# Page numbers read into registers ahead of their transfers, and one matrix product less in the last level of an inverse

## What was changed

It has three parts.

1. In the last level of the RWKV inverse PE leaves out L849, and its signal comes behind L847. DVE leaves out the subtraction into `Mb` and counts two into `c_inverse` with the one into `MTb`. The other levels are as before. `Mb` isn't read after its last level.
2. A new function `pages_of` reads the 16 page numbers of a sequence into 16 registers. `keys_of` and `values_of` take them, so that both use one reading. On SP this is done ahead of the keys of 0, 1 and 2, ahead of the wait for the last memory block for 3, and behind the values of 3 for 4, 5 and 6 at once (48 numbers). ACT reads those of 7 ahead of its first exponentials.
3. The last pairs are shared out otherwise. SP issues keys of 4 and 5, then (behind `u_outmm` 1) values of 4 and 5, keys of 6, values of 6. ACT issues the keys of 7 within pair 1, behind `u_logits` 2, and the values of 7 within pair 2.

The core of the diff:

```diff
-                        nc.tensor.matmul(stream(3 * s + 1, s)[:, j, :], Yb[:, q, :], MTb[:, q, :], start=True, stop=True)
-                    for j, q in enumerate(range(4)[qs]):
-                        mm = nc.tensor.matmul(stream(3 * s + 2, s)[:, j, :], MTb[:, q, :], Yb[:, q, :], start=True, stop=True)
+                        mm = nc.tensor.matmul(stream(3 * s + 1, s)[:, j, :], Yb[:, q, :], MTb[:, q, :], start=True, stop=True)
+                    if l < levels - 1:
+                        for j, q in enumerate(range(4)[qs]):
+                            mm = nc.tensor.matmul(stream(3 * s + 2, s)[:, j, :], MTb[:, q, :], Yb[:, q, :], start=True, stop=True)
                     mm.then_inc(S("c_mm"), 1)
...
+                    last = l == levels - 1
+                    nc.vector.tensor_tensor(MTb[:, qs], MTb[:, qs], stream(3 * s + 1, s), ALU.subtract).then_inc(S("c_inverse"), 2 if last else 1)
+                    if not last:
+                        nc.vector.tensor_tensor(Mb[:, qs], Mb[:, qs], stream(3 * s + 2, s), ALU.subtract).then_inc(S("c_inverse"), 1)
...
             sp.wait_ge(S("d_stored"), 48)
-            keys_of(sp, 2)
-            values_of(sp, 2)
+            early = pages_of(sp, 2)
+            keys_of(sp, 2, early)
+            values_of(sp, 2, early)
             weights_in(sp, LD[1]["v"])
+            early = pages_of(sp, 3)
             sp.wait_ge(S("out_taken"), LD[1]["v"].o1)
-            keys_of(sp, 3)
+            keys_of(sp, 3, early)
             sp.wait_ge(S("p_masked"), 16 + CREDIT)
-            values_of(sp, 3)
-            for p in (2, 3):
-                sp.wait_ge(S("u_logits"), p - 1)
-                for i in range(2):
-                    keys_of(sp, 2 * p + i)
+            values_of(sp, 3, early)
+            late = {b: pages_of(sp, b) for b in (4, 5, 6)}
+            sp.wait_ge(S("u_logits"), 1)
+            keys_of(sp, 4, late[4])
+            keys_of(sp, 5, late[5])
+            sp.wait_ge(S("u_outmm"), 1)
+            values_of(sp, 4, late[4])
+            values_of(sp, 5, late[5])
+            sp.wait_ge(S("u_logits"), 2)
+            keys_of(sp, 6, late[6])
+            sp.wait_ge(S("u_outmm"), 2)
+            values_of(sp, 6, late[6])
...
+        def pages_of(eng, b):
+            return [page_of(eng, b, g) for g in range(NPG)]
...
+            last = pages_of(act, 7)
             exps(0)
...
-                if p in (1, 2):
-                    for i in range(2):
-                        values_of(act, 2 * p + 2 + i)
+                if p == 1:
+                    act.wait_ge(S("u_logits"), 2)
+                    keys_of(act, 7, last)
+                if p == 2:
+                    values_of(act, 7, last)
```

More of the change, by code:

```diff
@@ L923, in chunk_dve @@
                     dve.wait_ge(S("c_mm"), 2 * (5 * n + l) + (s - 1))
-                    nc.vector.tensor_tensor(MTb[:, qs], MTb[:, qs], stream(3 * s + 1, s), ALU.subtract).then_inc(S("c_inverse"), 1)
-                    nc.vector.tensor_tensor(Mb[:, qs], Mb[:, qs], stream(3 * s + 2, s), ALU.subtract).then_inc(S("c_inverse"), 1)
+                    last = l == levels - 1
+                    nc.vector.tensor_tensor(MTb[:, qs], MTb[:, qs], stream(3 * s + 1, s), ALU.subtract).then_inc(S("c_inverse"), 2 if last else 1)
+                    if not last:
+                        nc.vector.tensor_tensor(Mb[:, qs], Mb[:, qs], stream(3 * s + 2, s), ALU.subtract).then_inc(S("c_inverse"), 1)
             dve.wait_ge(S("c_w1mm"), n + 1)
@@ L1883, in pages_in @@
             sp.wait_ge(S("t_chunk"), 5 * NS)
-            keys_of(sp, 0)
-            values_of(sp, 0)
+            early = pages_of(sp, 0)
+            keys_of(sp, 0, early)
+            values_of(sp, 0, early)
             weights_round(sp, LD[1]["k"], 1)
-            keys_of(sp, 1)
-            values_of(sp, 1)
+            early = pages_of(sp, 1)
+            keys_of(sp, 1, early)
+            values_of(sp, 1, early)
             sp.wait_ge(S("d_stored"), 48)
-            keys_of(sp, 2)
-            values_of(sp, 2)
+            early = pages_of(sp, 2)
@@ L1902, in page_of @@
+            late = {b: pages_of(sp, b) for b in (4, 5, 6)}
[9 more added lines that the diff above has]
+            values_of(sp, 6, late[6])
         def page_of(eng, b, g):
             return eng.value_load(PT[0:1, b * NPG + g:b * NPG + g + 1], min_val=0, max_val=a["pool_k"].shape[0] - 1)
-        def keys_of(eng, b):
+        def pages_of(eng, b):
+            return [page_of(eng, b, g) for g in range(NPG)]
@@ L1906, in keys_of, with values_of @@
+        def keys_of(eng, b, pages=None):
+            pages = pages or pages_of(eng, b)
             for g in range(NPG):
                 eng.dma_start(KS[b % 4][:, g * PAGE:(g + 1) * PAGE],
-                              a["pool_k"][ds(page_of(eng, b, g), 1)].rearrange("o d n -> (o d) n")).then_inc(S(f"pages{b // 2 % 2}"), 16)
-        def values_of(eng, b):
+                              a["pool_k"][ds(pages[g], 1)].rearrange("o d n -> (o d) n")).then_inc(S(f"pages{b // 2 % 2}"), 16)
+        def values_of(eng, b, pages):
@@ L1911, in values_of @@
             for g in range(NPG):
                 eng.dma_start(VS[b % 4][:, g, :],
-                              a["pool_v"][ds(page_of(eng, b, g), 1)].rearrange("o n d -> (o n) d")).then_inc(S(f"pv{b // 2 % 2}"), 16)
+                              a["pool_v"][ds(pages[g], 1)].rearrange("o n d -> (o n) d")).then_inc(S(f"pv{b // 2 % 2}"), 16)
         def d_index_pool(pool):
```

## The program it belongs to

```python
def step(St, inp):
    r_t, w_t, k_t, v_t, kk_t, a_t = inp
    sa = jnp.einsum('bhij,bhj->bhi', St, kk_t)
    St = St * w_t[:, :, None, :] - sa[..., None] * (kk_t * a_t)[:, :, None, :] + v_t[..., None] * k_t[:, :, None, :]
    return St, jnp.einsum('bhij,bhj->bhi', St, r_t)
```

```python
def dsa_sample(q, k_new, v_new, qi, ki_new, wi, pool_k, pool_v, pool_ki, page_table):
    ki_past = pool_ki[page_table].reshape(B, past, D_I)
    ...
    score = indexer_scores(qi, wi, ki_all)
    _, idx = lax.top_k(score, topk)
    ...
    return gqa_attend(q, kg, vg, valid)
```

## The kernel as it stood

| | us |
|---|---|
| median of 3 runs | 2939.85 (2938.38 to 2940.04) |
| the profiled execution | 2946.3 |
| its span, first to last instruction | 2944.5 |
| PE busy | 2414.5 (82%) |
| DVE busy | 1228.7 (42%) |
| ACT busy | 593.5 (20%) |
| mean granted clock of TensorE | 0.872 of full speed |
| mean over the span, DMA | 71 GB/s |

### Profiler output for the unedited kernel

How to read it: one execution, slowest core, us unless ns; L and a number is a source line. 1 busy time by engine, 2 the same in 40 slices (tenths; PEclk the granted TensorE clock), 3 DMA queues, 4 the chain that set the end, 5 groups by cost and what they waited for, 6 DMA issues and landing times.

```text
span 2944.5 us, 40237 instructions
## 1 busy us (share of the span) xinstructions
PE 2414.5 (82%) x15546; PEld 2115.4 (72%) x15546; DVE 1228.7 (42%) x1659; ACT 593.5 (20%) x880; POOL 260.4 (9%) x206
## 2 busy tenths in 40 slices
PE   7965488886789899999999358865647989999997
PEld 7953477776777699999999222244426858999997
DVE  4326644447421443332232566197812224433322
ACT  3111111110200332222121221111112113222221
POOL 0000011110100011110100200000000101111000
PEclk9975798899899999999999655577768999999999
DMA  3210000000343322222211100122132531222221
GB/s 135 85 54 0 0 0 0 0 1 16 111 175 103 123 77 79 85 79 85 87 65 58 52 27 14 51 86 84 35 95 94 202 136 65 79 79 85 85 79 62
DMA packets 89994, 208.26 MB, mean 71 GB/s; under 512 B 11488, under 2 KB 51584, under 8 KB 84384
## 3 DMA queue, kind: packets, MB, share of 16 engines
q1 hardware_dynamic: 74688, 184.67, 18.5%
q0 software_dynamic: 2656, 15.86, 1.4%
q10 hardware_dynamic: 12544, 6.30, 0.7%
HBM read 198.11 MB, written 8.67 MB: 70 GB/s over the span
## 4 chain that ended last, share of the span: by engine, by line
PE 69%; DVE 15%; SPq 6%; issue 4%; ACT 2%; DMA 1%; ACTq 1%; DVEq 0%; POOL 0%; POOLq 0%
PE ps L375 34%; PE ps L1425 10%; PE ps L327 4%; SPq L1903 2%; PE ps L847 1%; PE ps L849 1%; PE ps L842 1%; DVE SC L1801 1%; SPq L1866 1%; DVE SC L1798 1%; PE ps L1179 1%; SPq L1907 1%; PE ps L1119 1%; SPq L1872 1%; PE ps L1161 1%
## 5 line engine op out<-in xcount | busy, mean ns | idle before, releaser
L375 PE MATMUL ps<-split 128*128 128x288 f32 x7632 | 1037.6, 299 | 65.6 <-DVE split L421 40.0
L375 PEld LDWEIGHTS ps<-split 128*128 128x128 f32 x7632 | 1033.6, 191 | 69.0 <-issue 63.7
L388 ACT ACTIVATE split<-ring 128x1024 fp32r<-128x1024 f32 (+1 forms) x191 | 212.0, 1113 | 929.8 <-PE ps L375 686.9
L394 DVE TENSOR_TENSOR split<-ring,split 128x1024 fp32r<-128x1024 f32 (+1 forms) x191 | 247.3, 1296 | 204.9 <-ACT split L388 204.9
L1425 PE MATMUL ps<-hidden_high,split 128*128 128x288 f32 x1408 | 248.5, 299 | 9.3 <-DVE split L394 9.3
L1425 PEld LDWEIGHTS ps<-hidden_high,split 128*128 128x128 f32 x1408 | 209.5, 191 | 9.7 <-issue 9.7
L1425 PE MATMUL ps<-hidden_low,split 128*128 128x288 f32 x704 | 152.8, 299 | 0.0
L327 PE MATMUL ps<-H,ring 128*128 128x288 f32 x512 | 125.0, 406 | 2.4 <-DVE H L336 2.4
L1409 POOL TENSOR_TENSOR PM<-PM,for_constants 128x576 f32<-128x576 f32 x44 | 81.3, 1848 | 496.5 <-ACT PM L1371 496.5
L327 PEld LDWEIGHTS ps<-H,ring 128*128 128x128 f32 x512 | 97.0, 190 | 29.6 <-issue 1.6
L1425 PEld LDWEIGHTS ps<-hidden_low,split 128*128 128x128 f32 x704 | 114.4, 191 | 0.0
(11 more groups left out here) (440 smaller groups left out, 2926.3 us busy)
## 6 DMA issues: line engine op xcount, KB each, us to landing
ring<-in_w_gu SPq DMA_DIRECT2D x88, 512.0 KB, 3.3
ring<-in_w_d SPq DMA_DIRECT2D x32, 704.0 KB, 4.0
PJ<-in_mk SPq DMA_DIRECT2D x12, 1024.0 KB, 7.4
PM<-in_mv SPq DMA_DIRECT2D x12, 1024.0 KB, 7.4
ring<-in_w_ein SPq DMA_DIRECT2D x22, 512.0 KB, 3.4
ring<-in_w_oin SPq DMA_DIRECT2D x17, 512.0 KB, 3.3
ring<-in_w_xk SPq DMA_DIRECT2D x16, 512.0 KB, 3.7
ring<-in_w_xv SPq DMA_DIRECT2D x16, 512.0 KB, 3.9
```

The source lines that it names most:

```text
L375: mm = nc.tensor.matmul(ps[:, 2 * (o % 2) + h, 0:HT], lhsT[:, c % 2, w], rhs[:, kt, h * HT:(h + 1) * HT], start=(kt == 0 and n == 0), stop ...
L388: nc.scalar.activation(g.w_parts[0][:, c % 2, :], ring[:, b % SLOTS, 0:g.kt * P], ACT.Copy).then_inc(S("w_high"), 1)
L394: nc.vector.tensor_tensor(wl[:, c % 2, :], ring[:, (g.g0 + c) % SLOTS, 0:g.kt * P], wh[:, c % 2, :], ALU.subtract)\
```

## On the chip

The kernel now needs 1.5% less time.

| | before | after |
|---|---|---|
| median of the runs, side by side on one chip | 2939.94 (2938.38 to 2941.6) | **2896.12** (2893.26 to 2898.23) |
| ratio, 95% interval | | 0.985 (0.9835 to 0.9864) |
| the profiled execution | 2946.3 | 2895.75 |
| its span | 2944.5 | 2893.9 |
| mean granted clock | 0.872 | 0.879 |

The change takes 43.8 us off the median. Between the two profiled executions it is 50.6. The forecast was 53.8 off, 2886. So the direction and the range held, and 10 us are to be explained, about a third of them by the terms of the sum.

A forecast was written before the change was run, and what follows sets the result against it. The prediction took PE and DVE, plus stretches where the core waits for SP to issue transfers, as the bound. Part 1's 9.7, part 2's 13.2 and part 3's 30.9 sum to 53.8 us off 2939.85: 2886, range 2870 to 2908.

The forecast's parts named there:

- The 1.08 per run: RWKV inverse, last level: L799 starts 1.08 us earlier per chunk; nine runs give 9.7 us.
- unless its Y is late: RWKV last level: stream 1's L847 directly follows stream 0's unless ACT's copy of Y, ending at 393.78, is late.
- The 49.3 for two sequences: SP's page issue for sequences 1 and 2 ahead of the memory values' weights: 49.3 us instead of 71.5.
- the cover of 7.3: Memory values' weights: they land at 1999.3, 7.3 us before PE is ready for them at 2006.6.
- value page at 0.45: SP's page issue: a value page, with no address step left, costs 0.45 us; no trace row showed it.
- key page at 0.52: SP's page issue: a key page with its number at hand costs 0.52 us, one address step and the DMA.
- a gain of 3.1: Sample group, pair 3: PE doesn't stand, so transposes and outputs run faster, 3.1 us, between 0 and 4.2.
- The 3.2 of ACT: Sample group, pair 3: ACT issues 16 values instead of 32, so the exponentials start 3.2 us sooner.
- The frame: Whole sum: 53.8 us taken from one execution of 2946.3 and subtracted from the median 2939.85, its 0.2% excess called irrelevant.
- overlapping loads: Rival on SP's number reads: the sequencer runs them at 0.30 us each, part 3 gains another 13, 2873; chance 0.08.
- slow queue: Rival: SP's hardware queue sets the page pace; at 0.95 us a page the kernel loses 20 us, 2960; chance 0.04.
- Dear loads: Rival on SP's number reads: back to back they cost 0.90 us each, gain 34.7, 2905; chance 0.09.

The follow-up runs named there:

- repeated kernel before: The kernel before the change, run and traced once more with no edit: 2940.09 us, ratio 1.0001, span 2939.3.
- in company: The kernel after with the last level's L849 and both subtractions computed again, set against the kernel after: 2904.22 us against 2896.12.
- part 3 alone: The kernel before with only the late SP and ACT edits: numbers of 3 to 7 read ahead, last pages shared out otherwise. 2917.42 us, ratio 0.9925.
- the one with the filler: The kernel after with 85 unused transposes on PE ahead of the wait for pair 3's keys: 2895.27 us, no different from the kernel after.
- part 1 alone: The kernel before with only the RWKV edits, leaving out L849 and the second subtraction in the last level: 2934.08 us, ratio 0.9979.

## Looking back

### Why the prediction was right, and where it was off

The terms, between the two profiled executions, and against the repeated kernel before (its span 2939.3, after 2893.9):

| us gained | forecast | first trace of before | repeated before |
|---|---|---|---|
| to the start of pair 3's logits | 47.5 | 2219.29 - 2173.53 = 45.8 | 2215.64 - 2173.53 = 42.1 |
| from there to the end | 6.3 | 4.8 | 3.3 |
| span | 53.8 | 50.6 | 45.4 |
| medians | | 43.8 | 43.8 |

**Part 1: the mechanism right, the size too large.** 9.7 forecast, 6.0 alone and 8.1 in company. The 1.08 per run measured 0.87: "unless its Y is late" was weighed with ACT's end at 393.78 against 393.82, but the weights of stream 1's L847 are loaded behind that end, so its products come 0.1 later, and the subtraction costs 0.1 more. That the traces show 9.3 to 10.0 from first to last L799 is 7.8 of the level and the rest of the clock in other levels, which the sum didn't have.

**Part 2: right.** 13.2 forecast, 12.2 by time. From before to after the lead of the same DVE step (L1814) grows from 11.3 (2005.35 against 1994.06) to 24.8 (2030.52 against 2005.70), by 13.5. The 49.3 for two sequences were 2 x (1969.76 - 1944.78) = 50.0, and the cover of 7.3 took up the rest.

**Part 3: the mechanism right, the size too large.** Counted from the first key of sequence 3, the logits of pair 3 were forecast at 2194.7 - 2110.5 = 84.2 and came at 88.0. The 3.8 are: values of 3, 8.8 for 7.2; values of 4 and 5, 15.3 for 14.4; keys of 6, 9.2 for 8.3; the landing behind the last issue's end, 2.56 for 2.01; keys of 3 to 5 together 0.4; the loads gave back 0.5. The value page at 0.45 was the term without a row of its own, and it was too small. It leaned on 1.28 / 3 = 0.43, but 1.28 runs to the end of the third issue; with 0.33 for that one the starts stand (1.28 - 0.33) / 2 = 0.475 apart, and that is what came: a value page took 0.47 to 0.49 for sequences 1, 2, 4 and 5, and 0.55 for sequence 3 (why, was not tried; with part 3 alone those of 3 took 7.49, 0.47 each). The key page at 0.52 held (0.51 to 0.53) but for the keys of 6 (0.58), the number at 0.57 was 0.56.

The next step, that after the logits all goes as before but faster, missed the *logits*. From their start to the outputs behind them they took 2226.93 - 2219.29 = 7.6 before, behind a wait of 20.13 us, and 9.5 after, behind one of 11.20 and with the granted clock at 0.50 up to 2182: 1.9 us. The prediction had looked for the clock behind the logits and counted it as a gain of 3.1. In the first trace that gain is there (from the exponentials to `H` 10.38 instead of 13.71). But in the repeated before the outputs take 4.10 without any change, and in the eleven traces beside the first they take 4.10 in seven and 5.77 or 6.06 in four. So 2.1 of the 3.1 is nothing that this change secures. The 3.2 of ACT are right (3.24 to 0.04).

**The frame: wrong.** "That execution stands 0.2% above the median, which matters nothing for a difference" is the step that cost most. An execution 6.4 above the median is longer at particular places. One was in the outputs, where a term of the sum took it for something that the change would save; another was ahead of RWKV, where the trace of after has most of it too (327.51) though its time is at the median. Of the 10 us between forecast and result, 3.2 are terms of the sum, 6.4 are this excess, and 0.4 is the profiled execution of after standing below its own median. That the result still fell into the range is owed to its width: it was set for dear and for overlapping loads, neither of which came, and had nothing in it for this. It is not settled which stages hold all of it, since the same code's stages move by 1 to 3 us between executions.

**The rivals.** The slow queue is out: pages go at 0.47 to 0.61 in runs of 16 to 48, also with two queues issuing. Dear loads and overlapping loads are out: 0.56 each, 96 in a row. The waits were forecast at about 22 and 7, and are 21.46 and 11.20.

The Trainium skill, "DMA: Bandwidth & Descriptors", section "Issuing engines are not separate DMA queues", says that issuing on several engines at once saves only the time on the sequencer, which is usually small beside the transfer. This kernel isn't that usual case: a page cost its issuer 1.09 us against some 0.24 us of the DMA engines. Parts 2 and 3, which change only what SP and ACT do and transfer the same pages, saved 35.6 us, and reading 32 numbers in SP's idle time 17.0 more. But it was not the sharing that saved them: the new shares without the reading cost 19 us. The same page's floor of about 600 ns for a `tensor_load` (section "Latency and other measured facts") is near what a load with its assertion takes here, 0.557, and above the 0.27 of the load alone.

### What to carry to other kernels

When transfers are small (here 64 KB) and their addresses come from a table, count what the issuing engine does per transfer, not the bytes: a number read costs as much as the issue. Read the numbers in time in which the queue idles, since in a block on the path they still cost their whole time (48 loads, 27 us). And before a term is taken from one execution, look whether that execution stands off the median: here 6.4 of the 10 us by which the forecast missed were that excess. A repeated trace of the kernel before tells which terms hold.

### What the runs showed of the hardware

- A load of a register from SBUF with its bounds assertion takes 0.557 us in a row of 96, and 0.56 in rows of 16 and 48. The address arithmetic of a key page stays with its DMA.
- A page of 64 KB with its address in a register goes every 0.47 us for values (the rows of the chain of after, 2150.76 to 2151.23) and every 0.52 for keys. Keys of 6 went every 0.58 (9.20 for 16) in the kernel after while ACT issues too, and every 0.61 in the one with the filler; in the kernel after the DMA engines were 0.77 busy at 214 GB/s in that stretch.
- In RWKV PE's granted clock rises within a chunk's first level, and where it rises differs from chunk to chunk and between executions: the same four products took 1.00 us in one trace and 0.66 to 0.68 in two others. Over nine runs it makes up to 2 us.
- Whether PE's last outputs ran in 4.10 or in about 6 differed between executions of the same code: 4.10 and 6.17 for the kernel before, 6.06 with part 1 alone, which touches nothing there. What decides it stays open. In the row of 6.17 the stretch's granted clock was 0.50. The row of part 1 alone, from its chain:

```profile
2228.86 6.06 PE ps L2047 x68
```
